# Feed-forward column slots: one 512-column matmul in place of two of 256

## The diff under test

In pairs 1 to 10 of each feed-forward block, u's high and low parts stand side by side in one tile, and the weights' high part is multiplied with both in one matmul of 512 columns that fills a whole bank: the first 256 columns take the product with u's high part, to which the weights' low part by u's high part is added, and the last 256 columns take the product with u's low part. A slot's two groups use two banks: 0 and 1 for gate, 2 and 3 for up, in every pair. ScalarE copies the last halves out of PSUM, VectorE adds the first halves to them; silu and product then read from SBUF. Pair 0 moves to banks 4 and 5. TensorE's waits follow: a gate slot waits for the sum of the pair before, an up slot for the product of the pair before. In the last row slots the wait for the last hidden rows comes one part later.

```diff
-        u_hi = sb("u_hi", [P, KD, S], F32R)
-        u_lo = sb("u_lo", [P, KD, S], F32R)
+        u = sb("u", [P, 2, KD, S], F32R)
+        u_hi, u_lo = u[:, 0, :, :], u[:, 1, :, :]
...
+        def wide_halves(bank):
+
+            return [ps[:, bank:bank + 2, S * i:S * i + S] for i in range(2)]
...
-                A(act2[:, pair % 2, :], ps[:, (2 * which + 2 * p) % 4, :], ACT.Silu).then_inc(act_ready.sem, 1)
+                if p == 0:
+                    A(act2[:, pair % 2, :], ps[:, 4, :], ACT.Silu).then_inc(act_ready.sem, 1)
+                else:
+                    A(act2[:, pair % 2, :].rearrange("p (a n) -> p a n", a=2), wide_halves(0)[1], ACT.Copy)\
+                     .then_inc(gate_low.sem, 1)
+
+            def silu_of_sum(l, which, p):
+
+                pair = FFN_PAIRS * which + p
+                act.wait_ge(gate_summed.sem, gate_summed.at(l, pair + 1))
+                A(act2[:, pair % 2, :], act2[:, pair % 2, :], ACT.Silu).then_inc(act_ready.sem, 1)
+
+            def up_lows(l, which, base, p):
+
+                pair = FFN_PAIRS * which + p
+                emptied(base + (2 * p if p < FIRST_PAIRS else FFN_IN2 + 2 * (p - FIRST_PAIRS)) + 1)
+                act.wait_ge(h_ready.sem, h_ready.at(l, pair - 1))
+                A(mul2[:, pair % 2, :].rearrange("p (a n) -> p a n", a=2), wide_halves(2)[1], ACT.Copy)\
+                 .then_inc(up_low.sem, 1)
...
                     silu(l, which, base, p)
                     early(n)
                     ahead(n + 1)
+                    if p > 0:
+                        silu_of_sum(l, which, p)
+                        up_lows(l, which, base, p)
...
-                V.tensor_tensor(mul2[:, pair % 2, :], ps[:, (2 * which + 2 * p) % 4 + 1, :], act2[:, pair % 2, :], ALU.mult)\
-                 .then_inc(mul_ready.sem, 1)
+                up = mul2[:, pair % 2, :]
+                if p == 0:
+                    V.tensor_tensor(up, ps[:, 5, :], act2[:, pair % 2, :], ALU.mult).then_inc(mul_ready.sem, 1)
+                else:
+                    dve.wait_ge(up_low.sem, up_low.at(l, pair + 1))
+                    pairs = up.rearrange("p (a n) -> p a n", a=2)
+                    own.done(V.tensor_tensor(pairs, wide_halves(2)[0], pairs, ALU.add))
+                    V.tensor_tensor(up, up, act2[:, pair % 2, :], ALU.mult).then_inc(mul_ready.sem, 1)
...
+            def gate_sum(l, which, p):
+
+                pair = FFN_PAIRS * which + p
+                if p > 0:
+                    dve.wait_ge(gate_low.sem, gate_low.at(l, pair + 1))
+                    gate = act2[:, pair % 2, :].rearrange("p (a n) -> p a n", a=2)
+                    V.tensor_tensor(gate, wide_halves(0)[0], gate, ALU.add).then_inc(gate_summed.sem, 1)
...
                     ahead(n)
+                    gate_sum(l, which, p)
                     early(n)
                     ahead(n + 1)
                     hidden(l, which, base, p)
...
+            def wide_slot(n, bank0):
+
+                hi, lo = col_view(n)
+                for a, k in [(a, k) for a in range(2) for k in range(KD)]:
+                    if a == 0 and k % 4 == 0:
+                        split_part(n, k // 4)
+                    c = slice(P * a, P * a + P)
+                    M(ps[:, bank0 + a, :], hi[:, k, c], u[:, :, k, :], start=k == 0, stop=False)
+                    ins = M(ps[:, bank0 + a, 0:S], lo[:, k, c], u_hi[:, k, :], start=False, stop=k == KD - 1)
+                ins.then_inc(slot_used, 1)
...
-                bk = (2 * which + 2 * p) % 4
-                pe.wait_ge(act_ready.sem, act_ready.at(l, pair - 1))
-                column_slot(n, bank(bk), u_hi, u_lo)
+                if p > 1:
+                    pe.wait_ge(gate_summed.sem, gate_summed.at(l, pair))
+                wide_slot(n, 0)
                 if p == 1:
-                    turn_back(3 * l + 2 * which, ((bk + 2) % 4, (bk + 3) % 4))
-                pe.wait_ge(mul_ready.sem, mul_ready.at(l, pair - 1))
-                column_slot(n + 1, bank(bk + 1), u_hi, u_lo)
+                    turn_back(3 * l + 2 * which, (4, 5))
+                else:
+                    pe.wait_ge(mul_ready.sem, mul_ready.at(l, pair))
+                wide_slot(n + 1, 2)
...
-                pe.wait_ge(h_ready.sem, h_ready.at(l, first + 3))
-                last_rows(base + FFN_OUT2 + 2, 2, h_hi, h_lo, rows_done.sem)
+                pe.wait_ge(h_ready.sem, h_ready.at(l, first + 2))
+                last_rows(base + FFN_OUT2 + 2, 2, h_hi, h_lo, rows_done.sem, late=(h_ready.sem, h_ready.at(l, first + 3)))
```

More of the change, by code:

```diff
@@ L301, in build @@
         h_ready = signal("h_ready", 2 * FFN_PAIRS)
+        gate_summed = signal("gate_summed", 2 * FFN_PAIRS)
+        gate_low = signal("gate_low", 2 * FFN_PAIRS)
+        up_low = signal("up_low", 2 * FFN_PAIRS)
         vec_turned, vec_ready = sem("vec_turned"), sem("vec_ready")
@@ L710, in feed_forward @@
                     ahead(n + 1)
+                    if p > 0:
+                        silu_of_sum(l, which, p)
+                        up_lows(l, which, base, p)
+                    else:
+                        act.sem_inc(gate_low.sem, 1)
+                        act.sem_inc(up_low.sem, 1)
                     if which == 1 and l == DEPTH - 1 and p == 5:
@@ L1045, in hidden @@
                 split(mul2[:, pair % 2, :].rearrange("p (a n) -> p a n", a=2), h_hi[:, k, :], h_lo[:, k, :], h_ready.sem)
+            def gate_sum(l, which, p):
[4 more added lines that the diff above has]
+                    V.tensor_tensor(gate, wide_halves(0)[0], gate, ALU.add).then_inc(gate_summed.sem, 1)
+                else:
+                    dve.sem_inc(gate_summed.sem, 1)
             def feed_forward(l, which, base):
@@ L1452, in row_slot, with last_rows @@
                 row_part(n, ks, act_hi, act_lo, range(TT), first, last, bank0).then_inc(slot_used, 1)
-            def last_rows(n, k0, act_hi, act_lo, done, bank0=4, ready=None):
+            def last_rows(n, k0, act_hi, act_lo, done, bank0=4, ready=None, late=None):
                 for tt in range(TT):
@@ L1461, in last_rows @@
                         ins.then_inc(slot_used, 1)
+                    if late is not None and tt == 0:
+                        pe.wait_ge(*late)
                     ins = row_part(n + 1, (k0 + 2, k0 + 3), act_hi, act_lo, (tt,), False, True, bank0)
@@ L1541, in feed_forward @@
                 for p in range(FIRST_PAIRS):
-                    pe.wait_ge(h_ready.sem, h_ready.at(l, FFN_PAIRS * which + p + 1))
+                    pe.wait_ge(h_ready.sem, h_ready.at(l, FFN_PAIRS * which + (FIRST_PAIRS if p == FIRST_PAIRS - 2 else p + 1)))
                     row_slot(base + 2 * FIRST_PAIRS + p, (2 * p, 2 * p + 1), h_hi, h_lo, p == 0, False)
```

## What the kernel has to compute

```python
def swiglu(u, w_in, w_out):
    gate, up = jnp.split(u @ w_in, 2, axis=-1)
    return (jax.nn.silu(gate) * up) @ w_out

for l in range(DEPTH):                       # DEPTH = 2
    h = swiglu(rmsnorm(x, ffn1_pre_g[l]), ffn1_w_in[l], ffn1_w_out[l])
    x = x + 0.5 * rmsnorm(h, ffn1_post_g[l])
    ...                                      # mixer
    h = swiglu(rmsnorm(x, ffn2_pre_g[l]), ffn2_w_in[l], ffn2_w_out[l])
    x = x + 0.5 * rmsnorm(h, ffn2_post_g[l])
```

## Where the time went without the edit

| | |
|---|---|
| time, median of 3 runs | 2078.55 us (2078.49 to 2080.72) |
| profiled execution, its own time | 2078.51 us |
| its span | 2076.7 us |
| mean granted TensorE clock | 0.997 of full speed |
| TensorE matmul busy | 2045.6 us (99%), 14684 instructions |
| VectorE busy | 1266.1 us (61%) |
| ScalarE busy | 928.7 us (45%) |
| DMA | 178 GB/s mean |
| chain that ended last | PE 94%, DVE 4%, ACT 1% |
| split, VectorE half (L947) | 1208 ns mean, 658 instructions |
| split, ScalarE half (L631) | 1041 ns mean, 658 instructions |

### Profiler output for the unedited kernel

One profiled execution on the slowest core, in us unless ns is written; L12 is line 12 of the kernel. 1 busy time (PEld: TensorE's weight loads), 2 busy tenths in 40 slices (PEclk: granted clock), 3 DMA queues, 4 the chain that ended last, 5 costly groups with the idle time before them and its releaser, 6 DMA issues.

```text
span 2076.7 us, 33956 instructions
## 1 busy us (share of the span) xinstructions
PE 2045.6 (99%) x14684; PEld 1924.5 (93%) x14684; DVE 1266.1 (61%) x1537; ACT 928.7 (45%) x1254; POOL 101.8 (5%) x211
## 2 busy tenths in 40 slices
PE   9999999999999999999999999999999999999997
PEld 8989998999999998999999999999989899889986
DVE  6546768467466654655569755565665555666565
ACT  4334464434344433533454643443443345654343
POOL 1002000000000000100200000000011001010000
PEclk9999999999999999999999999999999999999999
DMA  7556355535555555555655464455556655345552
GB/s 263 183 189 206 131 193 185 182 122 183 186 181 202 171 180 198 179 186 186 205 168 169 157 223 134 160 185 181 198 173 198 214 190 170 103 145 175 184 199 84
DMA packets 282035, 369.69 MB, mean 178 GB/s; under 512 B 6679, under 2 KB 253751, under 8 KB 281886
## 3 DMA queue, kind: packets, MB, share of 16 engines
q1 hardware_dynamic: 276864, 352.34, 51.4%
q0 software_dynamic: 4528, 14.85, 2.2%
q10 hardware_dynamic: 494, 0.32, 0.1%
HBM read 366.28 MB, written 1.08 MB: 177 GB/s over the span
## 4 chain that ended last, share of the span: by engine, by line
PE 94%; DVE 4%; ACT 1%; issue 0%; POOL 0%; DMA 0%; DVEq 0%; POOLq 0%; ACTq 0%
PE ps L1446 22%; PE ps L1428 20%; PE ps L1430 20%; PE ps L1429 20%; PE ps L1497 4%; DVE w_lo L947 1%; PE ps L1471 1%; PE ps L1730 1%; DVE u_lo L1004 1%; PE ps L1570 1%; PE ps L1752 1%; DVE a L1088 1%; ACT u_hi L665 1%; PE ps L1479 0%; PE ps L1713 0%; PE ps L1777 0%
## 5 line engine op out<-in xcount | busy, mean ns | idle before, releaser
L947 DVE TENSOR_TENSOR w_lo<-raw,w_hi 128x1024 fp32r<-128x1024 f32 (+1 forms) x658 | 767.5, 1208 | 434.7 <-ACT w_hi L631 433.8
L631 ACT ACTIVATE w_hi<-raw 128x1024 fp32r<-128x1024 f32 (+1 forms) x658 | 653.3, 1041 | 523.9 <-PE ps L1430 302.8
L1428 PE MATMUL ps<-u_hi,w_hi 128*128 128x256 f32 x2992 | 854.2, 285 | 1.7 <-DVE w_lo L947 1.6
L1430 PE MATMUL ps<-u_hi,w_lo 128*128 128x256 f32 x2992 | 846.6, 283 | 0.0
L1429 PE MATMUL ps<-u_lo,w_hi 128*128 128x256 f32 x2992 | 846.6, 283 | 0.0
L1428 PEld LDWEIGHTS ps<-u_hi,w_hi 128*128 128x128 f32 x2992 | 574.1, 192 | 6.2 <-issue 5.5
L1429 PEld LDWEIGHTS ps<-u_lo,w_hi 128*128 128x128 f32 x2992 | 574.2, 192 | 2.5 <-issue 1.9
L1430 PEld LDWEIGHTS ps<-u_hi,w_lo 128*128 128x128 f32 x2992 | 574.1, 192 | 0.0
L1446 PE MATMUL ps<-w_hi,h_hi 128*128 128x512 f32 x496 | 154.2, 392 | 0.3 <-DVE h_lo L1285 0.3
L1446 PE MATMUL ps<-w_lo,h_hi 128*128 128x512 f32 x496 | 153.6, 391 | 0.0
L1446 PE MATMUL ps<-w_hi,h_lo 128*128 128x512 f32 x496 | 153.6, 391 | 0.0
(11 more groups left out here) (260 smaller groups left out, 2037.0 us busy)
## 6 DMA issues: line engine op xcount, KB each, us to landing
raw<-in_w_mix_in_dram SPq DMA_DIRECT2D x112, 1024.0 KB, 5.1
raw<-in_ffn_w_in_dram SPq DMA_DIRECT2D x88, 1024.0 KB, 5.1
raw<-in_ffn_w_out_dram SPq DMA_DIRECT2D x40, 1024.0 KB, 5.0
raw<-in_w_ret_out_dram SPq DMA_DIRECT2D x16, 1024.0 KB, 5.2
raw<-in_w_up_dram SPq DMA_DIRECT2D x16, 1024.0 KB, 5.5
raw<-in_w_down_dram SPq DMA_DIRECT2D x16, 1024.0 KB, 5.0
raw<-in_w_in_dram SPq DMA_DIRECT2D x9, 1024.0 KB, 6.1
raw<-in_w_lru_out_dram SPq DMA_DIRECT2D x8, 1024.0 KB, 5.2
```

Of the source, the lines that this page charges most:

```text
L631: A(parts(n)[0][:, part], raw[i % RAW][:, part], ACT.Copy).then_inc(heads_done, 1)
L947: V.tensor_tensor(parts(n)[1][:, part], raw[i % RAW][:, part], parts(n)[0][:, part], ALU.subtract)\
L1428: M(dst[a], hi[:, k, c], act_hi[:, k0 + k, :], start=first and k == 0, stop=False)
L1430: ins = M(dst[a], lo[:, k, c], act_hi[:, k0 + k, :], start=False, stop=last and k == KD - 1)
```

## A guess before measuring

TensorE was taken to bound the column slots; from 2078.55 us, 1280 merges x 13.2 ns = 16.9 us saved, less about 1 us of waits at block ends, gave 2062.5 us, range 2059.0 to 2068.0.

## Measured

Run time stayed within half a per cent, down by 0.48%.

The changed kernel takes 2069.13 us (median of 5 runs, 2066.56 to 2070.01) against 2078.55 before: ratio 0.9952, 95% interval 0.994 to 0.9963. It is 9.4 us faster; forecast were 16 us and a range that ended at 2068.0.

A forecast was written before the change was run, and what follows sets the result against it.

The forecast's parts named there:

- The bound: First feed-forward block's column slots: TensorE, busy 80.00 of 80.00 us, alone sets the pace unless a new wait appears.
- The 1 us or so allowed for new waits: Ends of the feed-forward blocks: about 1 us of waits allowed for against the saving.
- The added copies and sums: Beside TensorE's slots: 1.3 us after gate, 2.0 after up, under 5.55 us slots; VectorE about 8.5 us per 11.1 us pair.
- The strongest way to the slower side: Single gate and up banks: VectorE's sums queue behind split halves in 40 pairs, TensorE waits 48 us, about 2110; slower 0.04.
- the 13.2 ns saved: Column slots, pairs 1 to 10: one wide matmul at 226.8 ns replaces two narrow ones costing 240.0 ns.
- the 16.9 us reckoned: Four feed-forward blocks: 1280 merges at 13.2 ns each, all on the path that sets the end.

The follow-up runs named there:

- Order by eights: The changed kernel with eight wide matmuls and then the eight narrow ones of a column group, in place of alternating them: 2064.61 us, ratio 0.9934 to before.

## Review

### Why the prediction was wrong: the right bound, the right direction, and a saving per matmul that was too large

**The bound held.** It was said that TensorE alone sets the pace of the column slots. In the changed kernel it is busy in 79.00 of 79.00 us of the first block's column slots at the full granted clock, and its waits over the whole span are those of before. The 1 us or so allowed for new waits at the ends of the blocks did not come about either.

**The added copies and sums cost nothing, as forecast.** VectorE went from 49.59 us in 80 to 59.00 in 79 of that stretch, and TensorE waits for no sum, copy or product. The strongest way to the slower side, TensorE held up in 40 pairs of slots by sums queued behind weight splits (2110 us), did not come about.

**The step that failed is the 13.2 ns saved where one wide matmul (512 columns) replaces two narrow ones (256).** It set a wide matmul at 226.8 ns, read from row slots in which all matmuls have 512 columns, and a narrow one at 120.0 ns, read from slots in which all have 256; together 346.8 for a wide and a narrow one, against 360.0 for three narrow ones. In the changed slot the two sizes alternate, and there such a pair takes 353.3 ns in 67 of 80 slots and 346.7 in the other 13. The saving was 6.7 ns in most slots. Of the 16.9 us reckoned, 67 x 16 x (353.3 - 346.8) ns = 7.0 us are missing. Another 0.5 us went before the first column slot, which starts at 30.50 us and not at 30.01: sixty matmuls on the identity matrix at the kernel's start, which the change does not touch, took 9.44 us and not 8.86. That leaves 9.4 us, and the span fell by 2076.7 - 2067.3 = 9.4.

**The main cause is a slow rhythm into which TensorE falls where wide and narrow matmuls alternate: 353.3 ns for a wide and a narrow one in 67 of 80 slots, against 346.8 by their paces apart.** With the same matmuls in the order wide, wide, narrow, narrow a wide and a narrow one took 348.3 ns and the kernel 2062.65 us (ratio 0.9918, interval 0.9902 to 0.9935, against 0.9952, 0.994 to 0.9963, for the change). With every matmul 512 columns wide, new weights each time, the operand in two pieces and the matmuls of a group all in one PSUM bank, a matmul took 226.7 ns (one run), so the price of the wide matmul alone was right. With u's two parts side by side in memory such a pair stayed at 353.3 ns (2067.11 us), and with the PSUM bank changed after every pair too (2067.8 us): neither the operand's layout nor the bank is the cause.

**Two statements of the Trainium skill beside this.** Its page "TensorE: Matmul & The Clock Gate", section "Back-to-back issue gap", gives N / 2.4 + 2.5 ns as the gap of an isolated matmul of N columns at the full clock; an estimate by it is 215.8 and 109.2 ns here. The traces have 226.7 and 120.0 ns among equals at a granted clock of 1.00, so the measurement decides. The same page's section "What happens when you issue a matmul" says that TensorE can pull weight loads ahead of matmuls still running. The trace of the changed kernel agrees: the load for the next wide matmul is recorded from 60.07 us, as the narrow one before it starts, and that wide one starts at 60.19 (this view sets starts 0.16 us ahead of the chain).

```profile
60.07 0.28 PE L1489 MATMUL ps<-u,w_lo 128*128 128x256 f32 x1
60.19 0.40 PE L1488 MATMUL ps<-u,w_hi 128*128 128x512 f32 x1
...
60.07 0.19 PEld L1488 LDWEIGHTS ps<-u,w_hi 128*128 128x128 f32 x1
```

**What stays open.** What inside TensorE makes the slow rhythm is not shown; that the load of the next weights must go by under the short matmul is a guess that no run here tests. Nor is it shown what put 13 slots of one block into the fast rhythm, at 346.7 ns with the sizes alternating all the same. It began right behind eight transposes and ended at the row slots, but the same transposes in the other three blocks brought no change, and a small matmul ahead of every slot left all 80 in the slow one. So alternating sizes can run in either rhythm, and only the slow one costs. Order by eights (349 ns, 2064.61 us), with fewer changes of size, was no better than by twos, so the price does not go by the number of changes alone.

### What to carry to other kernels

A matmul's pace read from a stretch where all matmuls have one size holds for such a stretch; where sizes alternate, take a margin (here 6.5 ns per wide and narrow pair, half of the 13.2 reckoned) and try the order of the matmuls first, since putting like sizes together by twos cost nothing here and gave back most of it (2069.13 to 2062.65 us). The trace of before had a sign of this: where row slots follow the narrow column slots, the first 13 wide matmuls of a stretch take 228.5 ns each, and all 192 of it 226.8 on the mean. Where an engine without idle time misses its sum, look at the steps from start to start, slot by slot, before looking for waits. Work added on engines that are not the bound was free here, with VectorE at 59.00 of 79 us and no new wait on TensorE; look at both before you count on it.

### What the runs showed of the hardware

- One stream of matmuls has two steady paces. In the changed kernel the steps from a wide start to the next go 350, 360, 350 ns and round again (1.06 us for three) in 67 slots, and evenly at 346.7 ns in 13 slots in a row, with the same instructions and the clock at 1.00 in both blocks' stretches.
- After eight narrow matmuls the wide ones take 228 to 236 ns for five steps before they come to 227; the narrow ones are at 119 to 120 ns after the first.
- A matmul of 128 columns on plain float32 operands at the head of a slot is recorded as two matmuls with a weight load each and cost 0.22 us, where one of 256 columns on fp32r operands takes 0.12 us in its steady stream.
